# A decoder layer on eight cores: projection pieces behind the value products, weight loads timed anew, differential scores in pairs

## The chip, the cores and the metric

One Trainium2 chip, all 8 cores. Each core computes 2 of the 16 sequences and shares nothing with the others. The metric is the device time of the slowest core in microseconds (us); less is better.

## The reference, cut to what matters

```python
# x: (16, 2048, 1024) f32; one layer
proj = x @ w_in                      # q, k and v of both mixers, 24 gates, 2048 merge gates
# mixer A, native sparse attention, 8 heads in 2 groups: three branches
o_cmp, probs = compressed_attention(q_nsa, k_cmp, v_cmp)      # 127 compressed blocks
idx  = select_blocks(probs, S)                                # top 8 of 32 blocks of 64 keys
o_slc = selected_attention(rope(q), rope(k_s), v_s, idx)
o_win = window_attention(rope(q), rope(k_w), v_w)             # 512 keys back
y_a = g0 * o_cmp + g1 * o_slc + g2 * o_win
# mixer B, differential attention, 4 heads, causal
a = softmax(q1 k1) - lam * softmax(q2 k2);  y_b = rmsnorm(a @ v_df) * (1 - lambda_init)
merged = sigmoid(gm0) * (y_a @ w_a) + sigmoid(gm1) * (y_b @ w_b)
h = layer_norm(alpha * x + merged @ w_o)
out = layer_norm(alpha * h + (silu(h @ w_gate) * (h @ w_up)) @ w_down)
```

## The kernel before, in words

Each core runs its two sequences one after the other, each in stages: x transposed into `xT` (x), the projections of mixer A and its compressed keys (np), mixer A's attention (na), mixer B's attention (da), the merge (mg), the output projection with the first layer norm (wo), the feed-forward block (ff). The stages x, np, na and ff end in a barrier of all engines; da, mg, wo and ff run into each other. All engines' programs are written out by hand, with semaphores (`tick` sets a point, `at` is waited for). There is no scheduler: what stands first in an engine's queue runs first.

**Mixer A's attention (na)** is a list of 248 steps per sequence (`nsa_steps`). A step is up to two PSUM banks of scores, 128x1024 at most. At step n TensorE writes scores(n) into banks 0 and 1 or 2 and 3 in turn (L863), having waited for the exponential of step n-2; then the transposes and the value products of step n-3 (`turns`, `values`: L880 for compressed blocks, L883 for the others). ScalarE takes one exponential a step (L959), GpSimd masks its diagonal parts (L986 to L994), VectorE closes each head's branch with the softmax division and frees the accumulator bank. Into these steps TensorE also gets the projections that mixer B needs, as 56 tiles of 8 matmuls of 512 columns in bank 7, cut into pieces of 1 to 3 matmuls, one piece a step (`fill`): tiles 0 to 15 are mixer B's values (weights `wdv`, L923), 16 to 55 its queries and keys (`dwbuf`, L931). ScalarE copies a finished tile out (`dp_copy`, L1149 to L1158), and the next tile's first piece waits for that copy. Of tiles 16 to 23 VectorE makes the rotary part (`turn_rotary`: L635 to L639), in its own queue ahead of the closings of the step that stands 3 before the tile's last one.

**Mixer B's attention (da)** is a list of 144 steps per sequence (`diff_steps`). Its scores have 64 rows on each side of the difference: two matmuls on different halves of TensorE's rows, into two banks (L1173). Value products are 8 matmuls of 129 columns a step (L1189). Every three steps form a slot. A gate slot holds 8 matmuls of the merge's gates in parts of 3, 3 and 2 (L1203) and a tanh of ScalarE (L1261); a turn slot holds the transposes of a finished block (L1217) and ScalarE's copy of it (L1240). In this kernel a step's scores stand singly:

```python
for n in range(len(steps) + 3):
    if n < len(steps):
        scores(n)                 # waits for the exponential of step n - 2
        ...                       # a turn, or a gate's last part
    if n >= 3:
        values(n - 3)
    ...                           # a gate's other parts
```

When a block ends, VectorE copies its accumulators out (L1318) before the next block's first value products may write them, and later levels it (L1347), for which the turn waits.

**Feed-forward (ff)**: two halves of 11 columns of 128. The weights `wgub` rotate in three buffers and `WDN` holds one half's down weights, in 11 transfers. All are issued from GpSimd's queue (L1575, L1701). Half 0's first twelve tiles use columns 0 to 2; the thirteenth needs column 3, whose buffer comes free after the tenth.

Of the kernel before, what the change touches and what calls it, by code (L numbers as in the profile page):

```python
# [225 lines left out]
def nsa_steps(s):  # L226
# [3 lines left out]
    out = []  # L230
# [51 lines left out]
    for n, st in enumerate(out):  # L282
        st["key"] = (s, n)
    n = 8
    for m in range(56):
        if m == 24:
            n = next(k for k, st in enumerate(out) if st.get("unit") == units[4])
        if m == 16:
            n = 74
        k = 0  # L290
        for piece in ((2, 2, 2, 2), (2, 1, 2, 1, 2), (3, 3, 2))[0 if m < 16 else 1 if m < 24 else 2 * (m % 2)]:
            out[n]["fill"] = (m, k, k + piece)
            n, k = n + 1, k + piece
# [70 lines left out]
def emit(nc, es, known):  # L364
# [87 lines left out]
    gT = place("np1", "gT", [128, 4, 2, 128], BF16)  # L452
    region("np2", 191, 199)
    xh = [place("np2", f"xh{i}", [128, 256], F32) for i in range(4)]
# [337 lines left out]
    def pool_np(s):  # L792
# [23 lines left out]
        pool.dma_start(out=w2k[:], in_=D["w2k"], max_dma_last_dim=2048).then_inc(*land("w2k", s))  # L816
        pool.dma_start(out=w2v[:], in_=D["w2v"], max_dma_last_dim=2048).then_inc(*land("w2v", s))
        pool.wait_ge(*at("ke0", s))
        pool.wait_ge(*at("ke1", s))
# [26 lines left out]
    def pe_na(s):  # L846
# [91 lines left out]
        for n in range(len(steps) + 3):  # L938
            st = steps[n] if n < len(steps) else {"fill": None}
            if n < len(steps):  # L940
                scores(n)
                if st["fill"] and st["fill"][2] == 8:
                    fill(st)
            if n >= 3:
                turns(steps[n - 3])
                values(n - 3)
            if st["fill"] and st["fill"][2] < 8:
                fill(st)
# [3 lines left out]
    def act_na(s):  # L952
        steps = nsa_steps(s)
        for n, st in enumerate(steps):
            b = 2 * (n % 2)
            act.wait_ge(*at("nqk", (s, n)))
            if n >= NPT:
                act.wait_ge(*at("npv", (s, n - NPT)))
            act.activation(out=PT[n % NPT][:, 0:st["width"]],  # L959
                           in_=ps[:, b:b + 2, :].rearrange("p a b -> p (a b)")[:, 0:st["width"]], func=AF.Exp,  # L960
                           scale=0.125).then_inc(*tick("nexp", (s, n)))
            if st["fill"] and st["fill"][2] == 8:
                dp_copy(s, st["fill"][0])
        end_stage(act, "act", s, "na")

    def pool_na(s):
        steps = nsa_steps(s)
        pool.dma_start(out=wdv[:], in_=D["wdv"], max_dma_last_dim=2048).then_inc(*land("wdv", s))
        for i in range(3):
# [29 lines left out]
    def dve_na(s):  # L999
# [95 lines left out]
        for n, st in enumerate(steps):  # L1095
            done = steps[n + 3]["fill"] if n + 3 < len(steps) else None
            if done and done[2] == 8 and NTT <= done[0] < NTT + 8:
# [63 lines left out]
    def pe_da(s):  # L1161
# [58 lines left out]
        for n in range(len(steps) + 3):  # L1220
            kind, early_part = None, n >= 3 and steps[n - 3]["first"]
            if n < len(steps):
                scores(n)
                st = steps[n]
                kind = st["slot"][0] if st["slot"] else None
                if kind == "turn" and st["part"] == 0:
                    seventh(st)
                    turn(st["slot"][1])
                if kind == "gate" and (st["part"] == 2 or early_part):
                    gate(st)  # L1230
# [458 lines left out]
    def pool_ff(s):  # L1689
        for half in range(2):  # L1690
            for jj in range(11):
                if half or jj >= 3:
                    ff_weights(s, 11 * half + jj)
                if jj == 2:
                    if half:
# [139 lines left out]
```

## Time and profile before

| | |
|---|---|
| median of 3 runs | 2706.57 us |
| the profiled execution | 2706.47 us, its span 2704.9 us |
| TensorE matmul busy | 2412.9 us (89%) |
| VectorE, ScalarE, GpSimd busy | 1217.0, 1217.3, 797.9 us |
| na, first sequence | 154 to 488 us |
| da, first sequence | 488 to 705 us |
| ff's thirteenth tile, first sequence | starts at 949.28 us |

Busy time of TensorE counts overlapping matmuls once; a row's number is the whole time from its first start to its last end, so the rate of matmuls is read from the starts.

### The profile page before, as it was taken

Reading aid. Unit: us, or ns where it says so; the run is one execution under the profiler, and the core shown is the slowest. Engines: PE = TensorE matmul, PEld = TensorE weight load, DVE = VectorE, ACT = ScalarE, POOL = GpSimd, SP = SyncE. Lnnn points to the kernel's source line nnn. Section 1 sums busy time; section 2 is a strip of 40 time slices with the busy share of each in tenths; the row PEclk is TensorE's granted clock in tenths of the full one; section 3 lists DMA queues with packets and bytes.
Section 4 is the critical chain, followed back from the end, with each engine's and each line's share of the span. In section 5 each row is a group of like instructions: output and inputs, shape, how many; then the busy total and the mean of one; then the engine's idle time right before and its main releaser. Section 6 shows DMA issues by size and latency. Waiting matters only on the chain.

```text
span 2704.9 us, 48562 instructions; the slowest of 8 cores (2692.7 to 2704.9 us)
## 1 busy us (share of the span) xinstructions
PE 2412.9 (89%) x16264; PEld 1236.6 (46%) x16544; DVE 1217.0 (45%) x2616; ACT 1217.3 (45%) x1578; POOL 797.9 (29%) x1427
## 2 busy tenths in 40 slices
PE   4978788888998899999979788888889988999998
PEld 2445455444444344444435454544444443444443
DVE  3755652344556412212675555524445662122237
ACT  2358768777414411011533686777772152100112
POOL 1133442333106500100641444424330163001018
PEclk9989999999999999999989898999999998999999
DMA  9520111601304532141673201116103216314302
GB/s 191 72 29 2 17 21 15 89 10 13 75 9 94 90 47 32 20 63 24 156 152 54 29 6 19 21 13 86 13 9 82 53 42 90 39 16 59 39 16 117
DMA packets 177470, 136.84 MB, mean 51 GB/s; under 512 B 89168, under 2 KB 162000, under 8 KB 176720
## 3 DMA queue, kind: packets, MB, share of 16 engines
q0 software_dynamic: 158736, 70.14, 22.2%
q1 hardware_dynamic: 18496, 63.59, 7.5%
q8 instruction: 142, 2.33, 0.4%
q14 instruction: 96, 0.79, 0.1%
HBM read 183.38 MB, written 16.78 MB: 74 GB/s over the span
## 4 chain that ended last, share of the span: by engine, by line
PE 71%; DVE 10%; ACT 8%; issue 7%; DMA 2%; POOL 1%; DVEq 0%; ACTq 0%; POOLq 0%; another core or an unknown queue 0%; SPq 0%
PE ps L1624 11%; PE ps L1593 11%; PE ps L1598 11%; PE ps L567 8%; PE ps L1189 4%; PE ps L863 4%; ACT PT L959 4%; PE ps L1203 3%; PE ps L931 3%; PE ps L1509 3%; PE ps L1173 2%; PE ps L1392 2%; PE ps L1384 2%; PE ps L883 2%; DMA xf<-x 1%
## 5 line engine op out<-in xcount | busy, mean ns | idle before, releaser
L959 ACT ACTIVATE PT<-ps 128x1024 bf16<-128x1024 f32 (+2 forms) x496 | 456.9, 937 | 159.7 <-PE ps L863 148.9
L1638 ACT ACTIVATE sgt<-ps 128x512 bf16<-128x512 f32 x176 | 105.1, 597 | 632.5 <-PE ps L1593 632.5
L1662 DVE TENSOR_TENSOR AT<-ps,sgt 128x512 bf16<-128x512 f32 x176 | 121.8, 692 | 510.8 <-PE ps L1598 480.2
L1593 PE MATMUL ps<-h1T,wgub 128*128 128x512 bf16 x1378 | 335.5, 384 | 12.9 <-DMA wgub<-wgu 11.3
L1598 PE MATMUL ps<-h1T,wgub 128*128 128x512 bf16 x1380 | 331.5, 380 | 1.5
L1252 ACT ACTIVATE DT<-ps 128x1024 bf16<-128x1024 f32 (+1 forms) x288 | 276.4, 979 | 100.5 <-PE ps L1173 99.0
L1624 PE MATMUL ps<-WDN,AT 128*128 128x512 bf16 x1377 | 304.7, 379 | 1.6
L990 POOL TENSOR_SCALAR_AFFINE_SELECT PT<-PT 128x128 bf16<-128x128 bf16 x512 | 147.8, 312 | 345.0 <-ACT PT L959 344.2
L1593 PEld LDWEIGHTS ps<-h1T,wgub 128*128 128x128 bf16 x1408 | 138.4, 99 | 178.8 <-issue 19.1
L1598 PEld LDWEIGHTS ps<-h1T,wgub 128*128 128x128 bf16 x1408 | 138.3, 98 | 168.1 <-issue 3.7
L931 PE MATMUL ps<-xT,dwbuf 128*128 128x512 bf16 x576 | 177.8, 385 | 37.9 <-ACT QD L1158 17.3
L1624 PEld LDWEIGHTS ps<-WDN,AT 128*128 128x128 bf16 x1408 | 137.2, 98 | 162.8
L1575 POOL DMA_DIRECT2D wgub<-wgu x44 | 38.5, 876 | 556.9 <-PE ps L1598 442.9
L883 PEld LDWEIGHTS ps<-VSW,PT 128*128 128x128 bf16 x3296 | 155.7, 99 | 89.2 <-issue 23.6
L1189 PE MATMUL ps<-VD,DT 128*128 128x129 bf16 x2176 | 180.9, 224 | 8.3 <-DVE ac L1318 5.2
L883 PE MATMUL ps<-VSW,PT 128*128 128x65 bf16 x3296 | 175.3, 196 | 11.9 <-POOL PT L990 6.2
L863 PE MATMUL ps<-Tq,KE 96*128 96x512 bf16 (+3 forms) x640 | 174.1, 353 | 5.2 <-ACT PT L959 4.1
L1189 PEld LDWEIGHTS ps<-VD,DT 128*128 128x128 bf16 x2176 | 135.2, 99 | 73.8 <-issue 51.8
L567 PE MATMUL ps<-xT,wbuf 128*128 128x512 bf16 x627 | 143.4, 387 | 22.2 <-SPq L560 11.0
L1203 PE MATMUL ps<-xT,mwbuf 128*128 128x512 bf16 x464 | 134.4, 386 | 12.3 <-ACT gth L1261 7.5
L1318 DVE COPY ac<-ps 128x387 f32<-128x387 f32 (+1 forms) x96 | 43.5, 510 | 179.4 <-PE ps L1189 178.3
L1509 PE MATMUL ps<-WO,MT 128*128 128x512 bf16 x500 | 117.9, 390 | 0.8 <-issue 0.2
(193 smaller groups left out, 3398.1 us busy)
## 6 DMA issues: line engine op xcount, KB each, us to landing
wgub<-wgu POOLq DMA_DIRECT2D x44, 512.0 KB, 5.6
xf<-x SPq DMA_DIRECT2D x32, 512.0 KB, 5.1
z2acc<-x SPq DMA_DIRECT2D x32, 512.0 KB, 7.4
out<-z2acc SPq DMA_DIRECT2D x32, 512.0 KB, 2.7
WDN<-wdn POOLq DMA_DIRECT2D x44, 256.0 KB, 10.7
mwbuf<-wgm POOLq DMA_DIRECT2D x32, 256.0 KB, 4.8
wbuf<-wn POOLq DMA_DIRECT2D x20, 256.0 KB, 7.9
dwbuf<-wd POOLq DMA_DIRECT2D x20, 256.0 KB, 4.3
```

Of the source, the lines that this page charges most:

```text
L567: mm = pe.matmul(pb(bank)[0:width, :], lhsT=w[:, k, :], rhs=xT[:, k, tg * 512:(tg + 1) * 512], start=k == 0, stop=k == 7)
L863: mm = pe.matmul(pb(b + off // 512)[:, off % 512:off % 512 + c1 - c0], lhsT=left, rhs=right, start=True, stop=True)
L883: mm = pe.matmul(pb(acc)[:, 65 * qb:65 * qb + 65], lhsT=p_, rhs=VSW[:, kb, v0 + g, 0:65], start=opens and c == c0, stop=closes and c + 128 ...
L931: mm = pe.matmul(pb(7), lhsT=dwbuf[i][:, k, :], rhs=xT[:, k, tg * 512:(tg + 1) * 512], start=k == 0, stop=k == 7)
L959: act.activation(out=PT[n % NPT][:, 0:st["width"]], in_=ps[:, b:b + 2, :].rearrange("p a b -> p (a b)")[:, 0:st["width"]], func=AF.Exp, sc ...
L1189: mm = pe.matmul(pb(4 + i // 3)[:, i % 3 * 129:i % 3 * 129 + 129], lhsT=DT[n % NDT][:, p0:p0 + 128], rhs=VD[:, kb, st["H"], 0:129], start= ...
L1203: mm = pe.matmul(pb(7), lhsT=mwbuf[t % 4][:, k, :], rhs=xT[:, k, tg * 512:(tg + 1) * 512], start=k == 0, stop=k == 7)
L1252: act.activation(out=DT[n % NDT][:].rearrange("p (c q) -> p c q", c=2)[:, :, 0:w], in_=ps[:, b:b + 2, 0:w], func=AF.Exp, scale=0.125).then ...
L1509: mm = pe.matmul(pb(b + hf), lhsT=MT[:, kc, tt * 128:(tt + 1) * 128], rhs=WO[:, kc, hf * 512:(hf + 1) * 512], start=kc == 0, stop=kc == 7)
L1593: mm = pe.matmul(pb(b), lhsT=wgub[j % 3][:, k, 0:128], rhs=h1T[:, k, cs], start=k == 0, stop=k == 7)
L1598: mm = pe.matmul(pb(b + 1), lhsT=wgub[j % 3][:, k, 128:256], rhs=h1T[:, k, cs], start=k == 0, stop=k == 7)
L1624: mm = pe.matmul(pb(b + hf), lhsT=AT[:, jj, tt * 128:(tt + 1) * 128], rhs=WDN[:, jj, hf * 512:(hf + 1) * 512], start=jj == 0, stop=jj == 10)
```

## The change

Five edits.

1. In na every piece of a tile stands behind the step's value products; before, a tile's last piece stood ahead of them. ScalarE's copy moves from behind the exponential of the tile's last step to ahead of the next exponential, which is the same place in its queue.
2. The pieces start at step 0 and not at step 8: tiles 0 to 2 in two pieces of 4 matmuls, tiles 3 to 15 in four of 2. The value tiles then end at step 57 (before: 71), and tiles 16 to 23 start at step 76 (before: 74). VectorE's rotary part moves from 3 to 2 steps ahead of the tile's last step.
3. `wdv` is loaded in stage np and not at the start of na; three work tiles of np move in SBUF to make its place free.
4. In da the scores of two steps stand together, at every even step.
5. In ff the down weights are issued behind column 5 of `wgub` and not behind column 2, in both halves.

```diff
@@ nsa_steps
-    n = 8
+    def pieces(m):
+        if m < 3:
+            return (4, 4)
+        if m < 16:
+            return (2, 2, 2, 2)
+        return (2, 1, 2, 1, 2) if m < 24 else (3, 3, 2) if m % 2 else (2, 2, 2, 2)
+
+    n = 0
     for m in range(56):
         if m == 24:
             n = next(k for k, st in enumerate(out) if st.get("unit") == units[4])
         if m == 16:
-            n = 74
+            n = 76
         k = 0
-        for piece in ((2, 2, 2, 2), (2, 1, 2, 1, 2), (3, 3, 2))[0 if m < 16 else 1 if m < 24 else 2 * (m % 2)]:
+        for piece in pieces(m):
             out[n]["fill"] = (m, k, k + piece)
             n, k = n + 1, k + piece
@@ emit
-    region("np2", 191, 199)
+    region("np2", 158, 166)
@@ pool_np
         pool.dma_start(out=w2v[:], in_=D["w2v"], max_dma_last_dim=2048).then_inc(*land("w2v", s))
+        pool.dma_start(out=wdv[:], in_=D["wdv"], max_dma_last_dim=2048).then_inc(*land("wdv", s))
@@ pe_na
                 scores(n)
-                if st["fill"] and st["fill"][2] == 8:
-                    fill(st)
             if n >= 3:
                 turns(steps[n - 3])
                 values(n - 3)
-            if st["fill"] and st["fill"][2] < 8:
+            if st["fill"]:
                 fill(st)
@@ act_na
         for n, st in enumerate(steps):
+            if n and steps[n - 1]["fill"] and steps[n - 1]["fill"][2] == 8:
+                dp_copy(s, steps[n - 1]["fill"][0])
             b = 2 * (n % 2)
...
-            if st["fill"] and st["fill"][2] == 8:
-                dp_copy(s, st["fill"][0])
@@ pool_na
-        pool.dma_start(out=wdv[:], in_=D["wdv"], max_dma_last_dim=2048).then_inc(*land("wdv", s))
@@ dve_na
-            done = steps[n + 3]["fill"] if n + 3 < len(steps) else None
+            done = steps[n + 2]["fill"] if n + 2 < len(steps) else None
@@ pe_da
+            if n < len(steps) and n % 2 == 0:
+                scores(n)
+                scores(n + 1)
             if n < len(steps):
-                scores(n)
@@ pool_ff
-                if jj == 2:
+                if jj == 5:
```

## Rows read from the trace of the kernel before

**Rows 1.** The page: its chain by engine, and its row of `wgub` transfers (last: landing).

```profile
PE 71%; DVE 10%; ACT 8%; issue 7%; DMA 2%; POOL 1%; DVEq 0%; ACTq 0%; POOLq 0%; another core or an unknown queue 0%; SPq 0%
...
wgub<-wgu POOLq DMA_DIRECT2D x44, 512.0 KB, 5.6
```

**Rows 2.** Timeline around ff's thirteenth tile, both sequences (start, time, engine, line).

```profile
920.43 7.99 POOL L1701 DMA_DIRECT2D WDN<-wdn  x11 [6.22 <-DVE z2acc L1482]
936.24 0.90 POOL L1575 DMA_DIRECT2D wgub<-wgu  x1 [7.82 <-PE ps L1598]
...
949.28 3.57 PE L1593 MATMUL ps<-h1T,wgub 128*128 128x512 bf16 x8 [6.69 <-DMA wgub<-wgu]
...
2274.73 3.57 PE L1593 MATMUL ps<-h1T,wgub 128*128 128x512 bf16 x8 [4.62 <-DMA wgub<-wgu]
...
2278.10 3.16 PE L1598 MATMUL ps<-h1T,wgub 128*128 128x512 bf16 x8
```

**Rows 3.** Timeline of TensorE over two steps and a half of a gate slot.

```profile
588.04 0.39 PE L1173 MATMUL ps<-QD,KD 64*128 64x512 bf16 x2
588.36 0.63 PE L1189 MATMUL ps<-VD,DT 128*128 128x129 bf16 x8
588.83 0.81 PE L1203 MATMUL ps<-xT,mwbuf 128*128 128x512 bf16 x3
589.57 0.39 PE L1173 MATMUL ps<-QD,KD 64*128 64x512 bf16 x2
...
590.33 0.62 PE L1189 MATMUL ps<-VD,DT 128*128 128x129 bf16 x8
590.88 0.39 PE L1173 MATMUL ps<-QD,KD 64*128 64x512 bf16 x2
```

**Rows 4.** TensorE at a diagonal step, two score pairs back to back (384 and 128 columns).

```profile
600.21 0.39 PE L1173 MATMUL ps<-QD,KD 64*128 64x384 bf16 x4
```

**Rows 5.** ScalarE from a turn slot into a gate slot.

```profile
580.08 0.68 ACT L1240 ACTIVATE YB<-ps,gcol 128x512 bf16<-128x512 bf16 x1
580.69 2.86 ACT L1252 ACTIVATE DT<-ps 128x1024 bf16<-128x1024 f32 x3
...
586.56 0.59 ACT L1261 ACTIVATE gth<-ps 128x512 f32<-128x512 f32 x1
587.04 1.03 ACT L1252 ACTIVATE DT<-ps 128x1024 bf16<-128x1024 f32 x1
588.59 1.02 ACT L1252 ACTIVATE DT<-ps 128x1024 bf16<-128x1024 f32 x1 [0.52 <-PE ps L1173]
```

**Rows 6.** TensorE's waits in da, first sequence: us in total, times, longest.

```profile
PE ps L1217 <- DVE ydb L1347: 7.3, 4, 2.6
PE ps L1189 <- DVE ac L1318: 2.5, 6, 0.5
```

**Rows 7.** ScalarE in na: a value tile's four steps, and the last eight steps, without pieces.

```profile
243.49 1.04 ACT L959 ACTIVATE PT<-ps 128x1024 bf16<-128x1024 f32 x1
...
248.14 1.04 ACT L959 ACTIVATE PT<-ps 128x1024 bf16<-128x1024 f32 x1
...
477.34 7.48 ACT L959 ACTIVATE PT<-ps 128x1024 bf16<-128x1024 f32 x8
```

**Rows 8.** TensorE's waits between 254 and 323 us: us in total, times, longest.

```profile
PE ps L880 <- DVE r L1019: 3.3, 2, 2.4
...
PE ps L883 <- DVE ytmp L1084: 1.8, 1, 1.8
PE ps L880 <- DVE ysum L1038: 1.0, 1, 1.0
```

**Rows 9.** VectorE's timeline at the first rotary part.

```profile
261.44 0.69 DVE L635 TENSOR_TENSOR dtmpA<-draw,ropec 128x512 f32<-128x512 f32 x1 [4.93 <-ACT draw L1156]
...
264.80 0.42 DVE L1084 TENSOR_TENSOR ytmp<-ps,rg 128x256 f32<-128x256 f32 x1
```

**Rows 10.** TensorE in the first steps of na.

```profile
160.86 0.48 PE L880 MATMUL ps<-VC,PT 128*128 128x97 bf16 x4 [0.92 <-DVE ysum L1038]
```

## The prediction

> **What bounds the kernel now.** I read the page first, then the timeline at the places that the diff touches, then TensorE's waits there. The chain that ended last is TensorE for 71% [rows 1], so an edit is worth what it takes from TensorE's queue or from a wait in it; work of other engines counts only where TensorE waits for it. Three places follow. In ff TensorE stands still once a sequence for a weight tile [rows 2]. In da it alternates between 64-row scores and 128-row products, and the starts show what each alternation costs [rows 3]. In na it waits for the closings that stand behind VectorE's rotary parts [rows 8], and elsewhere for ScalarE's copies, which no edit shortens. All sums are made against the profiled execution, 2706.47 us (span 2704.9 and 1.6 around it), which is the median of the runs to 0.1 us.
>
> **The down weights (edit 5).** Column 3 of `wgub` is issued at 936.24, 15.8 us after the eleven `WDN` transfers began to be issued, and has them ahead of it in the same queue [rows 2]. The tile that needs it starts at 949.28 after 6.69 us of idle, so TensorE was ready at 942.6. The median `wgub` transfer lands 5.6 us after its issue [rows 1]: with `WDN` behind it, it lands at 941.8, 0.8 before the need. The idle goes, and with it the clock's fall: the tile's first 8 matmuls take 3.57 us where 8 x 0.216 is 1.73 (512 columns at 2.4 GHz are 0.213), so they ran at the 1.2 GHz level, and the next 8 did so in part in the second sequence, 3.16 us. Sum: 6.7 + 1.7 in the first sequence, 4.6 + 1.7 + 1.3 in the second = **16.0 us**. Bounds: 12, if the transfer takes 2 us more than its median, and 17. The moved transfers are issued behind column 5, at about 944 to 952; column 6 is wanted some 20 us later and `WDN` itself over 100 us later; in half 1 they move behind the twelfth of 44 tiles. What queues behind them in GpSimd's queue is one `wgub` issue; I cost it at nothing, and if that cover were gone it would be a wait of the kind just removed.
>
> **Paired scores (edit 4), the gain.** In [rows 3], scores to products take 0.32 us (588.04 to 588.36), of which 0.11 is beyond the columns; gates to scores 0.74 for three matmuls of 0.216, 0.09 beyond; products to scores 0.55 against 0.47 products to gates. A score group thus costs about 0.20 us to enter and leave. Two score pairs back to back, together 512 columns, span the same 0.39 us as one of 512 [rows 4], so nothing is paid between them. Pairing saves 0.19 us a pair. 144 pairs would give 27 us, if TensorE were never held by anything else.
>
> The Trainium skill speaks against this in "TensorE: Matmul & The Clock Gate", Part 3, The mechanism: a weight load overlaps matmuls in flight only where it goes to other rows. The second step's weights go to the rows that the first is using, so by that rule what a load costs ahead of the products, 0.11 us, stays exposed inside the pair too, and over half of the gain is gone. The trace does not agree in [rows 4]; one form of step is all that shows it.
>
> **Paired scores, what they cost.** The second scores of a pair wait for the exponential of step n-1, and two value products and a gate part are queued behind them. I walked TensorE and ScalarE through six steps with these durations: scores 0.32 alone and 0.55 for two; eight products 0.46, 0.55 before scores; gate parts 0.65, 0.65, 0.43; an exponential starts 0.55 after its scores (588.04 to 588.59) and one follows another by 0.92 (three span 2.86), a tanh adds 0.48 to the row and a turn's copy 0.6 [rows 3, 5].
> - Two gate slots: before 8.95 us (two of 4.47), after 8.38. The later exponential is always back 0.1 us or more before the second scores ask. Gain 0.57.
> - A turn in an even step: before 9.02, after 9.07. ScalarE with tanh, copy and exponentials sets the pace, and the pair waits 0.9 for it.
> - A turn in an odd step: before 7.71, after 8.13. TensorE reaches the pair 0.9 early, and the second scores hold products and a gate part that it would have done. Loss 0.42.
>
> Of the 15 turns of a sequence 8 are even, 4 odd, and 3 (steps 45, 81, 117) wait for VectorE's levelling, at most 2.6 us each [rows 6]: VectorE needs its 12 us from the end of a block whatever TensorE does, so what TensorE saves in those seven steps is waited out again. That leaves about 44 steps in pure gate slots: 44/6 x 0.57 = 4.2 gained, 4 x 0.42 = 1.7 lost. And where a block's last and the next one's first products lie inside a pair (last step + 4 odd), the scores that covered VectorE's copy are gone: six such waits are 2.5 us now [rows 6], of them four of 0.49 in turn slots grow by up to 0.3 each, 1.2 lost. Net 1.3 a sequence, **3 us** in all. Bounds: -12 (each of the 30 turns loses 0.4) and 27 (every pair saves). I take the value near the low end since it is counted slot by slot from the rows.
>
> **Pieces behind the value products (edit 1).** A tile's chain is: scores of its last step, their exponential, the copy, the next tile's first piece. Between them TensorE does one piece, two value products and one set of scores, in either order; the piece (2 matmuls, 0.43) ends well before the exponential (1.0) in both, and so does not delay the copy. Cost nothing; where the products wait for a mask the piece no longer covers it, at most 0.43 at some few of 56 tiles. I take 0.3 a sequence, bounds 0 and 2.
>
> **Earlier pieces (edits 2 and 3).** Steps 58 to 71 lose their pieces. A value tile's four steps take 4.65 us (243.49 to 248.14), four steps without pieces 4 x 0.92 to 0.94 (eight span 7.48), 3.74 [rows 7]: 0.91 a tile, 3.5 tiles, 3.2 us a sequence. The 28 matmuls that come into steps 0 to 7 take 6 us of TensorE, and there it is waiting: each compressed head's products wait for VectorE's closing of the one before, one head in about 2 us, of which some 0.9 is TensorE's idle (one of four such waits stands in [rows 10]). A step's scores (0.2 to 0.65), products and 0.86 of pieces just fill 2.0. Step 2 must wait for the first tile's copy, which I put at 0.3 late, and GpSimd without the `wdv` issue masks 0.9 sooner. Net nothing, bounds -1 and +1. `wdv` in np takes a slot of GpSimd's queue 50 us before the stage ends and lands long before step 0.
>
> **The rotary part one step nearer.** VectorE at 3 steps ahead takes closings that TensorE has finished only after it has waited for the tile's copy and spent 2.9 us on the rotary part: copy out at 261.4, closing's release at 265.2 [rows 9]. Between 254 and 323 us, where all eight rotary parts of a sequence lie, TensorE waits 3.3 + 1.8 + 1.0 = 6.1 us for such closings, in four places [rows 8]. After the change the parts stand at steps 78, 83, ... 113. The release comes 3.8 us after the copy, and the copy 1.5 us after its exponential began (0.92 + 0.6). By steps of 0.9 to 1.4 us, the closings at steps 83 and 89 are then late by about 1.2 and 0.6 and one by 0.2; the others stand ahead of their rotary part or are wanted later. 6.1 - 2.0 = 4.1 a sequence. Bounds 1 and 6.
>
> Na: 2 x (3.2 + 4.1 - 0.3) = **14 us**, bounds 4 and 20.
>
> **Sum.** 2706.5 - 16 - 3 - 14 = 2673.5; I say **2673**.
>
> **Rivals.**
> - *Every pair saves its switches.* For it: rows 3 show them everywhere. Against: turn slots run at ScalarE's pace. 2706.5 - 16 - 27 - 14 = 2649. Chance 0.08.
> - *The pair waits (slower).* If the later exponential is back only after TensorE asks in gate slots too (its margin in my walk is 0.1 us at one pair in three, and a tanh is 0.48), a wait takes the place of the switch. From a mean wait of 0.19 + 30/144 = 0.40 us a pair the kernel is slower than before; at 0.6 it is 144 x 0.41 = 59 slower in da: 2735. Chance 0.04.
> - *Na gives nothing*: the rotary stalls only move to other closings and the early pieces delay steps 0 to 7 by what 58 to 71 win. 2687. Chance 0.15.
> - *The weight tile is late anyway*, its transfer slow from something else than `WDN`. 2689. Chance 0.08.
> - *The weight load inside the pair is exposed*, 0.1 us in each of the 22 pure gate pairs a sequence and part of it elsewhere: and most of the 3 us in da is gone, with 2 more in turn slots. 2678. Chance 0.10. (This is the rule of the Trainium skill, "TensorE: Matmul & The Clock Gate", The mechanism, that was weighed above.)
> - The forecast has the rest, 0.55.
>
> **Numbers.** The range goes from 2650 (ff and na at their upper bounds, 37, and da at 20 of its 27) to 2692 (ff alone, 16, and the rest 1 to 2 slower than before; or the weight tile late and na at half). A measurement of this kernel tells about 2% from no change, so faster by over 2% is under 2652: the first rival and little else, 0.10. Slower by over 2%: 0.02. Within: 0.88.
>
> **What would show it.** Ff: no idle before the thirteenth tile, `wgub` landing in 5 to 7 us. Da: scores of four matmuls from one start, products 0.55 after it; gate slots of 4.2 us; waits of scores for the exponential, absent before, in turn slots; waits for VectorE's levelling as long or longer. Na: steps 58 to 75 at 0.92 to 1.0 us; waits for closings between 254 and 323 of about 2 us; copies at the same rhythm after 323. The prediction is wrong if da's length moves by more than 10 us a sequence either way, or if the first 8 steps of na take over 2 us longer.

## The result, and the profile after

The changed kernel takes 2690.39 us (median of 4 runs, 2689.47 to 2691.21), the kernel before 2704.85 and 2706.57 in two runs. The ratio is 0.9943 with a 95% interval of 0.9919 to 0.9967: faster by 0.6%, 15.4 us, within the 2% that counts as no change. The prediction was 2673, or 33.5 us less; not even half of that came. The time does lie in the stated range of 2650 to 2692, near its upper end. In some runs here the cores of a die have a lower granted clock and a longer time; every number below leaves those out.

One core does not show where the time went, as the cores differ by more than the effects. The table gives medians over the eight cores of each profiled execution, in us, first / second sequence. A stage that an edit doesn't touch moves by up to 1.5 us from one kernel to the next (da in the second sequence: 213.8 before, 214.8 and 215.3 in two kernels with the same da), so less than that is not a gain or a loss by itself.

| | before | after | change | predicted |
|---|---|---|---|---|
| na | 337.2 / 337.1 | 333.3 / 335.2 | -3.9 / -1.9 | -7 / -7 |
| da | 215.7 / 213.8 | 213.7 / 214.2 | -2.0 / +0.4 | -1.3 / -1.3 |
| wo's first product to the first down product | 242.0 / 242.0 | 236.5 / 236.7 | -5.5 / -5.3 | -8.4 / -7.6 |
| x, np, mg, down products, tail | | | within 0.8 | 0 |

**Ff.** The page of after: the group that waited for `wgub`, its transfers, and those of `WDN` (last: median landing). Then the timeline, as [rows 2]: the issue on GpSimd, TensorE's thirteenth tile in both sequences.

```profile
L1601 PE MATMUL ps<-h1T,wgub 128*128 128x512 bf16 x1408 | 335.6, 381 | 3.2 <-DMA wgub<-wgu 3.2
...
wgub<-wgu POOLq DMA_DIRECT2D x44, 512.0 KB, 6.6
...
WDN<-wdn POOLq DMA_DIRECT2D x44, 256.0 KB, 14.4
```

```profile
932.01 0.98 POOL L1583 DMA_DIRECT2D wgub<-wgu  x1 [22.36 <-PE ps L1606]
...
939.46 7.79 POOL L1709 DMA_DIRECT2D WDN<-wdn  x11
...
939.51 1.89 PE L1601 MATMUL ps<-h1T,wgub 128*128 128x512 bf16 x8 [1.46 <-DMA wgub<-wgu]
...
2260.62 1.67 PE L1601 MATMUL ps<-h1T,wgub 128*128 128x512 bf16 x7 [1.76 <-DMA wgub<-wgu]
```

The down weights stand behind the tile, as the edit says. The tile still waits 1.5 and 1.8 us on this core (core 4; it waited 5.6 and 5.6 before, and core 2 of [rows 2] 6.7 and 4.6), and its eight matmuls take 1.89 in place of 3.57: the clock no longer falls. Column 3's transfer, from issue to landing, took 8.6 to 13.0 us on the eight cores before and takes 5.5 to 7.3 after (first sequence).

**Da.** TensorE's waits in da's first sequence (us in total, times, longest), to be held against [rows 6]; then two of its stretches, as [rows 3, 4].

```profile
PE ps L1223 <- DVE ydb L1355: 7.9, 3, 2.9
PE ps L1179 <- ACT DT L1260: 7.5, 13, 1.0
PE ps L1195 <- DVE ac L1326: 5.5, 7, 0.9
```

The kernel before, the same wait for the exponential:

```profile
PE ps L1173 <- ACT DT L1252: 0.4, 2, 0.2
```

```profile
589.25 0.39 PE L1179 MATMUL ps<-QD,KD 64*128 64x512 bf16 x2 [0.98 <-ACT DT L1260]
...
599.73 0.61 PE L1179 MATMUL ps<-QD,KD 64*128 64x512 bf16 x4
600.27 0.63 PE L1195 MATMUL ps<-VD,DT 128*128 128x129 bf16 x8
```

Four score matmuls lead to products after 0.54 us, as forecast (0.55). The second scores of a pair wait for the exponential 13 times, 7.5 us, where there were 0.4 us before.

**Na.** Two kinds of transposes matter here. For the selection transposes VectorE first chooses the key blocks (`nsel`) and TensorE then turns the choice for the scores to come; for the y transposes VectorE closes a head's output (`ybf`) and TensorE turns that. The views show TensorE's waits between 254 and 323 us, against [rows 8]; then TensorE and VectorE at the selection transposes; then TensorE at the first y transposes among the rotary parts, with the VectorE queue that they wait for, against [rows 9].

```profile
PE ps L892 <- POOL PT L1000: 3.2, 2, 2.5
PE ps L940 <- ACT draw L1162: 2.9, 7, 0.5
PE ps L920 <- DVE ybf L1092: 2.1, 1, 2.1
PE ps L872 <- ACT PT L968: 1.7, 4, 0.7
PE ps L889 <- DVE ysum L1044: 1.0, 1, 1.0
```

```profile
247.54 0.23 DVE L1065 TENSOR_SCALAR nsel<-pn 128x128 bf16<-128x128 f32 x1
...
248.02 0.38 PE L910 MATMUL ps<-ident,nsel 128*32 128x128 bf16 x4 [1.38 <-DVE nsel L1065]
...
249.75 1.04 PE L872 MATMUL ps<-Tq,KE 96*128 96x512 bf16 x2
250.59 0.64 PE L892 MATMUL ps<-VSW,PT 128*128 128x65 bf16 x8
```

```profile
267.58 0.81 DVE L643 TENSOR_TENSOR dtmpA<-draw,ropec 128x512 f32<-128x512 f32 x1 [1.39 <-ACT draw L1162]
...
270.51 0.17 DVE L1025 RECIPROCAL r<-ps 128x4 f32<-128x4 f32 x1
...
271.59 0.59 DVE L1092 TENSOR_TENSOR ybf<-ysum,ytmp 128x256 bf16<-128x256 f32 x1
...
272.43 0.54 PE L920 MATMUL ps<-ident,ybf 128*128 128x128 bf16 x4 [2.07 <-DVE ybf L1092]
```

Closings cost TensorE 3.1 us here where it was 6.1, but at two places in na TensorE now comes too early for VectorE. At the selection transposes it waits 1.4 us, which before it didn't: it is faster because it has no pieces, VectorE's chain of choosing is not. At step 89 the y transposes wait 2.1 us for the closing of step 83, which stands behind the rotary part at 267.58. The times of the steps' exponentials say the same. Here and below a stretch of steps is given as the mean of the cores, since means add up: steps 0 to 58 take 0.5 / 0.9 us more than before, steps 58 to 76 take 1.9 / 0.8 less (predicted 3.2), steps 76 to 128 take 2.6 / 1.9 less (predicted 4.1), and after them 0.6 / 0.3 is lost again.

### The profile page after: what moved, and what is told of

It is laid out like the page before. It is cut to its first block, busy times and chain, and to the rows that moved or that the text cites. A ratio compares the mean times of both kernels' runs of the same rounds, so it can differ in the third digit from the quotient of the medians.

```text
span 2688.1 us, 48838 instructions; the slowest of 8 cores (2680.2 to 2688.1 us)
## 1 busy us (share of the span) xinstructions
PE 2414.0 (90%) x16544; PEld 1237.8 (46%) x16544; DVE 1216.8 (45%) x2616; ACT 1213.6 (45%) x1578; POOL 804.1 (30%) x1427
## 4 chain that ended last, share of the span: by engine, by line
PE 70%; DVE 10%; ACT 9%; issue 6%; DMA 2%; POOL 1%; DVEq 1%; ACTq 0%; POOLq 0%; SPq 0%
PE ps L1632 11%; PE ps L1601 11%; PE ps L1606 11%; PE ps L575 8%; PE ps L872 4%; ACT PT L968 4%; PE ps L940 3%; PE ps L1209 3%; PE ps L1195 3%; PE ps L1517 3%; PE ps L1179 2%; PE ps L1400 2%; PE ps L1392 2%; PE ps L892 2%; PE ps L932 1%
## 5 line engine op out<-in xcount | busy, mean ns | idle before, releaser
L1260 ACT ACTIVATE DT<-ps 128x1024 bf16<-128x1024 f32 (+1 forms) x288 | 268.9, 977 | 93.9 <-PE ps L1179 92.6
L940 PE MATMUL ps<-xT,dwbuf 128*128 128x512 bf16 x640 | 189.9, 382 | 32.9 <-ACT QD L1164 14.8
L1195 PE MATMUL ps<-VD,DT 128*128 128x129 bf16 x2176 | 169.7, 225 | 14.1 <-DVE ac L1326 11.4
L1209 PE MATMUL ps<-xT,mwbuf 128*128 128x512 bf16 x512 | 140.1, 387 | 8.5 <-ACT gth L1269 7.7
```

Of the source, the lines that this page charges most:

```text
L940: mm = pe.matmul(pb(7), lhsT=dwbuf[i][:, k, :], rhs=xT[:, k, tg * 512:(tg + 1) * 512], start=k == 0, stop=k == 7)
L1195: mm = pe.matmul(pb(4 + i // 3)[:, i % 3 * 129:i % 3 * 129 + 129], lhsT=DT[n % NDT][:, p0:p0 + 128], rhs=VD[:, kb, st["H"], 0:129], start= ...
L1209: mm = pe.matmul(pb(7), lhsT=mwbuf[t % 4][:, k, :], rhs=xT[:, k, tg * 512:(tg + 1) * 512], start=k == 0, stop=k == 7)
L1260: act.activation(out=DT[n % NDT][:].rearrange("p (c q) -> p c q", c=2)[:, :, 0:w], in_=ps[:, b:b + 2, 0:w], func=AF.Exp, scale=0.125).then ...
```

## The experiments

The first four kernels start from the kernel before: three split the change, and the fourth takes the early start of the pieces out of na's part. All others start from the changed kernel. Times of one or two runs are given as such, without a ratio.

**Edit 5 alone.**

```diff
-                if jj == 2:
+                if jj == 5:
```

> The kernel before with edit 5 alone (down weights issued behind column 5). The prediction's term is 16 us, 8.4 and 7.6 in the two sequences: 2690 us. The other reading, taken from the two traces: the stall before the thirteenth tile differs from core to core, the prediction sized it on the core with the largest one, and a rest of 1 to 2 us of waiting for the weight tile is left; then the median core gains 5.5 and 5.3 us between wo's start and the down products, and the time is 2693 to 2696.

Ratio 0.9966 (0.9954 to 0.9978): 9.2 us. The second reading holds in the time and in the rest of waiting, though the median core gains more than its 5.5 and 5.3. The time from wo's first product to the first down product is 234.9 / 235.8, 7.1 / 6.2 less than before on the median core; in the first sequence the three cores with the largest stalls gain 9.9 to 10.4, the three with the smallest 1.4 to 3.4. TensorE's waits of the kernel before around ff's start, cores 1 and 7:

```profile
core 1 of [0, 1, 2, 3, 4, 5, 6, 7], span 2692.7 us
...
PE ps L1593 <- DMA wgub<-wgu: 2.5, 1, 2.5
...
core 7 of [0, 1, 2, 3, 4, 5, 6, 7], span 2704.6 us
...
PE ps L1593 <- DMA wgub<-wgu: 7.0, 1, 7.0
```

By core, first sequence: 6.3, 2.5, 6.7, 2.9, 5.6, 4.5, 2.9, 7.0, mean 4.8; second: mean 4.1. The prediction read core 2, the one with the page, at 6.7. On each core the stall is what the landing of column 3 took beyond 6.0 to 6.1 us: 12.8 us on core 2, 8.6 on core 1. With edit 5 alone it lands in 5.5 to 7.5 us, which is too late on some cores even with nothing ahead of it in its queue: up to 2.2 us of waiting stay. The core that is slowest in a run is so partly because its stall was large.

**Edit 4 alone.**

```diff
-                scores(n)
+            if n < len(steps) and n % 2 == 0:
+                scores(n)
+                scores(n + 1)
```

> The kernel before with edit 4 alone (scores of two steps together). The prediction's term is 3 us: 2703.5 us, da 1.3 shorter in each sequence. If every pair saved its 0.19 us: 2679. If the pair cost more than it saves in turn slots: da longer than before. The traces of the whole change show da 2.0 shorter in the first and 0.4 longer in the second sequence; if that is the edit itself and not what na hands over, it comes out here again.

Two runs took 2704.4 and 2704.9, the kernel before beside it 2704.0 (median). Da 214.3 / 213.9: 1.4 shorter and 0.1 longer. The edit is worth nothing that the measured time can tell, and da comes out as in the whole change, so na hands nothing over to it. TensorE's idle time in da (gaps over 0.1 us, mean of the cores) rises from 21 to 29 us a sequence: what the pairs save of its queue, they give back in waits.

**Edits 1 to 3 alone**, and **edit 1 with the nearer rotary part, pieces where they were**:

```diff
@@ nsa_steps, against the kernel with edits 1 to 3
-        if m < 3:
-            return (4, 4)
...
-    n = 0
+    n = 8
...
-            n = 76
+            n = 74
```

> The kernel before with edits 1 to 3 alone (all that touches na). The prediction's term is 14 us: 2692.5. By the traces of the whole change na gives 3.9 + 1.9 = 5.8: 2700.5, and steps 69 to 70 take 3.1 us as there, because TensorE reaches the selection transposes before VectorE has chosen. If the gain needs the other edits, na is as long as before.

> The kernel before with edit 1 and the rotary part at 2 steps ahead, but the pieces at their old places (steps 8 to 71 and 74 on); wdv is loaded in np. The prediction's terms: 4.1 us a sequence from the rotary part less 0.3 for the lost cover, and steps 58 to 71 as before: 7.6 in all, 2699. Rival: edit 1 costs by itself (a last piece behind the products delays ScalarE's copy, and what waits for masks has no cover), and the closings held up by the rotary part only change places: na within 1 us of before in both sequences, 2706.

Edits 1 to 3: ratio 0.9984 (0.9968 to 0.9999), na 334.6 / 333.8, that is 2.6 / 3.3 shorter. With the pieces at their old places: 0.9978 (0.9967 to 0.9990), na 333.0 / 332.5, 4.2 / 4.6 shorter. So the rotary part, the order and the load of `wdv` gave all of na's gain, and the early start, with tiles 16 to 23 at 76, took 1.6 / 1.3 of it back. Steps 76 to 128 are 3.5 / 3.6 shorter here, close to the 4.1 less 0.3 of the forecast; the other 0.8 comes in steps 0 to 4, where GpSimd masks without the `wdv` issue ahead of it. Edit 1 costs nothing that shows: steps 24 to 58, which have the same pieces in both, take 42.1 / 42.2 us before and 42.2 / 42.2 with it.

**The selection transposes 3 steps later.**

```diff
-            out[n0 + (12, 21, 18)[min(u[2], 2)]]["selT"] = units[i + 1]
+            out[n0 + (12, 21, 21)[min(u[2], 2)]]["selT"] = units[i + 1]
```

> The changed kernel with the selection transposes of the fourth query block 3 steps later (step 69 of the list and not 66, in both head groups). If VectorE's chain of choosing is what takes the gain of steps 58 to 71 (the step at which TensorE meets it takes 3.1 us and not 1.7), 3 steps of 0.93 us are more than the 1.6 it waits, and steps 58 to 76 get 1.5 us shorter a sequence: na -3 in all, 2687. Rival: VectorE is behind with its whole queue there, and the wait only moves to the closings or transposes that follow: na as in the changed kernel, 2690.

Ratio 0.9932 (0.9917 to 0.9947), some 3 us faster than the changed kernel. Na 333.5 / 332.2: the same in the first sequence and 3.0 shorter in the second, where the expectation had 1.5 in each. Steps 58 to 72 take 13.6 / 13.3 us, where the changed kernel takes 15.3 / 16.0 and the kernel before 17.1 / 16.8: the forecast's 3.2 us a sequence are there, and 3.5 even. But steps 72 to 76 take 5.0 and not 3.8. TensorE and VectorE there:

```profile
249.46 0.40 PE L910 MATMUL ps<-ident,nsel 128*32 128x128 bf16 x4
...
251.52 0.38 PE L920 MATMUL ps<-ident,ybf 128*128 128x128 bf16 x4 [0.88 <-DVE Tq L1073]
...
249.96 1.41 DVE L1073 COPY Tq<-ps 32x512 bf16<-32x512 bf16 x4 [0.70 <-PE ps L910]
```

The wait for the choice is gone, and the y transposes, which write the same bank, wait for VectorE's copies of the selection. Of the 1.7 / 2.7 us that steps 58 to 72 gain against the changed kernel, 1.1 / 1.2 has moved there.

**Rotary parts behind the closings of their step.**

```diff
         for n, st in enumerate(steps):
             done = steps[n + 2]["fill"] if n + 2 < len(steps) else None
-            if done and done[2] == 8 and NTT <= done[0] < NTT + 8:
-                turn_rotary(done[0])
             if st["selT"] is not None:
...
                 else:
                     close_sel(k1)
+            if done and done[2] == 8 and NTT <= done[0] < NTT + 8:
+                turn_rotary(done[0])
```

> The changed kernel with VectorE's rotary parts behind the closings of the same step and not ahead of them. If the closing of step 83 behind the rotary part of step 83 is what TensorE waits for at step 89 (4.0 and 3.6 us where the kernel before takes 1.4), steps 76 to 128 get 2 to 2.5 us shorter a sequence: 2685.5. Rival: the rotary part starts later by as much, ScalarE's next raw copy waits for it, and the projection pieces behind that: na as long or up to 3 us a sequence longer.

Ratio 0.9925 (0.9906 to 0.9945). VectorE's timeline and TensorE's waits between 254 and 323 us:

```profile
267.67 0.43 DVE L1092 TENSOR_TENSOR ybf<-ysum,ytmp 128x256 bf16<-128x256 f32 x1
268.01 0.78 DVE L643 TENSOR_TENSOR dtmpA<-draw,ropec 128x512 f32<-128x512 f32 x1
```

```profile
PE ps L940 <- ACT draw L1162: 3.3, 7, 0.6
PE ps L892 <- POOL PT L1000: 2.5, 1, 2.5
PE ps L872 <- ACT PT L968: 1.7, 4, 0.7
PE ps L889 <- DVE ysum L1044: 1.6, 1, 1.6
```

On this core (core 1) the closing of step 83 (line 1092) ends at 268.1, where it ended at 271.4 in the changed kernel, and the 2.1 us wait for `ybf` has no row any more. TensorE's wait for the raw copies (`draw`), which the rival expected to grow, is 3.3 us where it was 3.2 on the same core. Steps 84 to 92 take 9.2 / 9.2 us, 3.3 / 3.2 less than in the changed kernel, and na is 331.5 / 331.7, 1.8 / 3.5 shorter.

**30 of the 72 pairs**: both steps in gate slots, no block's first products in the pair. And **the other 42**.

```diff
-            if n < len(steps) and n % 2 == 0:
-                scores(n)
-                scores(n + 1)
+            if n < len(steps) and n - 1 not in pairs:
+                scores(n)
+            if n in pairs:
+                scores(n + 1)
```

> The changed kernel with 30 of the 72 pairs of da left: those with both steps in gate slots and no block's first products in the pair. If the prediction's walk holds (a pair in pure gate slots saves 0.19, pairs at odd turns and first products lose), da is 2 us shorter than in the changed kernel in each sequence: 2686. If all of a block's saving is waited out at VectorE's levelling, da stays within 0.5 us: 2690. If the trace of the pairs is a gain everywhere (paired turns too), da is longer by up to 42 x 0.19 = 8 us a sequence.

> The changed kernel with the other 42 pairs of da and not the 30 picked ones. If gains and losses of pairs add up: 30 pairs gave 8.0 and 6.6 us against before and all 72 gave 2.0 and -0.4, so these 42 cost 6.0 and 7.0: da 221.7 and 220.8. If the losses are those of the prediction's walk (odd turns and blocks' first products, 2.9 a sequence): 218.6 and 216.7. If a part of the 30 pairs' gain is not their own but comes from what the other 42 hold up at VectorE's levelling, da is between before and that: 216 to 218.

The 30 pairs: ratio 0.9886 (0.9866 to 0.9905), 15 us faster than the changed kernel; da 207.7 / 207.2, which is 8.0 / 6.6 less than before. TensorE's waits in da, first sequence, and its granted clock (the column after the engines) in most of that stage:

```profile
PE ps L1223 <- DVE ydb L1361: 9.1, 7, 2.5
PE ps L1209 <- ACT gth L1275: 4.3, 13, 0.8
PE ps L1195 <- DVE ac L1332: 4.3, 7, 0.9
PE ps L1223 <- ACT gth L1275: 2.5, 9, 0.6
PE ps L1179 <- ACT DT L1266: 0.8, 4, 0.2
```

```profile
488.00:696.00 208.00, 186.57 (x1744) 104.65 (x1741) 93.10 (x254) 160.32 (x194) 76.90 (x140) 0.99 0.29 37
```

The wait for the exponential is 0.8 and not 7.5, idle time is at the old 21 us, and the clock on this core is 0.99. Is the gain the clock's? Over the eight cores the mean granted clock in da is 0.97 / 0.98 before and 0.98 / 0.98 with the 30 pairs: it rose by 0.01 in the first sequence and not at all in the second, where da is 6.6 us shorter all the same. So at most a part of the first sequence's gain is the clock's. The other 42 alone take 2703.3 us in one run, da 221.4 / 219.9: 5.7 / 6.1 longer than before. The expectation by adding up was 221.7 / 220.8, so gains and losses of pairs add up and belong to their places. Against the changed kernel the 30 were expected to give 2 us a sequence, and 6.0 and 7.0 came: the prediction's walk had priced the losses too low. Medians over the cores, mean of the sequences, us against before, in the changed kernel:

| two steps | change |
|---|---|
| gate slot, parts 1 and 2 (28, 64, 100, 136) | -0.30 |
| gate slot, parts 2 and 0 (26, 62, 98, 134) | 0.00 |
| steps 40, 76, 112 | -0.52 |
| the two after an odd turn (24, 60, 96, 132) | +0.31 to +0.40 |
| a turn's last part and a gate with a mask (32, 68, 104) | +0.42 to +0.54 |
| a turn and a block's first, step 48, 84, 120 | +0.86, +0.28, +0.54 |

**The ninth and tenth tile of ff swapped.**

```diff
-FF_HEAD = [(0, 0), (1, 0), (0, 1), (1, 1), (0, 2), (1, 2), (2, 0), (2, 1), (2, 2), (0, 3), (1, 3), (2, 3)]
+FF_HEAD = [(0, 0), (1, 0), (0, 1), (1, 1), (0, 2), (1, 2), (2, 0), (2, 1), (0, 3), (2, 2), (1, 3), (2, 3)]
```

> The changed kernel with ff's ninth and tenth tile swapped, so that column 0 is done one tile (3.46 us) earlier and column 3 is issued that much earlier. If the 1.5 and 1.8 us of waiting that are left before the thirteenth tile are the transfer's own 6.6 us against the 6.9 us that two tiles leave less issue and release, they go in the first sequence and in the second: ff 1.5 shorter each, 2687. Rival: the tile that moves forward needs the last 128 tokens of the layer norm and waits for them; then nothing or up to 1 us a sequence slower.

It took 2688.2 us in one run, between the 2687 expected and the 2690 of no gain, so the time decides nothing. Of its trace four cores can be read. On no core is there a wait for `wgub` any more, and on those four ff is 0.3 and 0.8 shorter on the median, not 1.5: in the changed kernel the mean of that wait over the cores is only 0.5 and 0.7 us. Again the expectation was sized on the slowest core, which had the largest. The rival falls: the last tokens' `h1T` is in time.

**Tiles 16 to 23 from step 74.**

```diff
-            n = 76
+            n = 74
```

> The changed kernel with projection tiles 16 to 23 from step 74 and not 76. The kernel before with edit 1 and the nearer rotary part at the old places has na 4.2 and 4.6 shorter than before; edits 1 to 3 together only 2.6 and 3.3, with 3.1 us lost between steps 84 and 92. If it is the two steps by which tiles 16 to 23 are late (rotary parts then stand at the closings of steps 83 and 89), that loss goes and na is 2 us shorter a sequence than in the changed kernel: 331.5 and 332. Rival: steps 58 to 71 without pieces bring TensorE up against VectorE anyway, and na stays at 333 to 335.

2685.3 us in one run; na 332.5 / 333.2. Steps 84 to 92 are 2.9 / 2.9 shorter than in the changed kernel, so the two steps by which these tiles were late did make the stall of step 89. Of this 0.8 / 2.0 is left at the end of na. Against the kernel with the pieces at their old places, the early start costs 1.6 / 1.2 by step 58 and wins 1.9 / 0.7 from there to step 76: nothing is left. That is what the forecast's 3.2 came to.

**All together**, with 33 pairs chosen by the time of each; in the second kernel the rotary parts stand ahead of the closings again and the tiles start at 74.

```diff
+        pairs = [4, 6, 10, 12, 14, 16, 18, 28, 30, 34, 36, 40, 50, 52, 54, 64, 66, 70, 72, 76, 86, 88, 90, 100, 102, 106,
+                 108, 112, 122, 124, 126, 136, 138]
```

> The changed kernel with the selection transposes 3 steps later, the rotary parts behind the closings, the ninth and tenth tile of ff swapped, and 33 pairs of da chosen by what each pair's two steps took in the changed kernel against before. If the single gains add up: na -1.0 and -1.4, -1.8 and -3.4; ff -0.5 and -0.8; da -6.1 and -7.2 as with the 30 pairs, and 1 to 2 more a sequence: 2690 - 22 - 3 = 2665 us. Rival: na's two gains are the same one, since both free VectorE ahead of step 92: 2669.

> As the kernel with all of these together, but the rotary parts ahead of the closings as in the changed kernel and tiles 16 to 23 from step 74. If the places (rotary parts against the closings of steps 83 and 89) are what counts and not which of the two stands first: na as with the rotary parts behind, 2666 us. If starting them 2 steps earlier puts them against other closings: na 2 us a sequence longer, 2670.

The first took 2663.5 us in one run (na 330.7 / 330.3, da 209.8 / 207.0), the second 2670.0 to 2672.8 in three, ratio 0.9879 (0.9861 to 0.9897), with na 332.4 / 333.0. The two gains of na add up: 2.8 and 5.3 us over both sequences by themselves, 7.5 together. Of the two ways to get the rotary parts out of the way the order behind the closings is 1.7 / 2.7 better than the earlier place. The choice of 33 pairs is no better than the rule of 30 (da 207.7 / 207.7 in the second); the expected 1 to 2 us did not come.

**Selection transposes 2 steps later**, and besides **no pieces of 4 matmuls**.

```diff
-            out[n0 + (12, 21, 21)[min(u[2], 2)]]["selT"] = units[i + 1]
+            out[n0 + (12, 21, 20)[min(u[2], 2)]]["selT"] = units[i + 1]
@@ the second kernel besides
-        if m < 3:
-            return (4, 4)
```

> The kernel with all four improvements together, but the selection transposes 2 steps later than in the changed kernel and not 3. With 3, step 73 to 74 takes 1.94 us and not 1.0, as the y transposes stand right behind the selection and wait for VectorE's copies of it out of the same bank; 2 steps (1.9 us) still cover the 1.6 us that TensorE waited for the choice. If that is all of it: steps 72 to 76 take 3.8 us and not 5.0, steps 58 to 72 stay at 13.7 to 14.0, na 1 us shorter a sequence: 2661. Rival: the wait for the choice comes back by as much, na as with 3 steps: 2663.

> The same kernel with all value tiles in four pieces of 2 matmuls, from step 0 on (the value tiles then end at step 63 and not 57). In the changed kernel steps 0 to 24 take 1.0 to 1.4 us more than in the one with the pieces at their old places. If that is the price of the pieces of 4 matmuls in steps 0 to 5: steps 0 to 8 get 0.6 shorter and 6 steps more with pieces at about 0.23 each take 1.4, na 0.8 longer. If the price is that of having any piece while the first heads' closings are waited for: steps 0 to 8 stay, and na is 1.4 longer.

The first took 2661.3, 2661.9 and 2665.0 us, ratio 0.9847 (0.9823 to 0.9871), which is 41 us below the kernel before, and 1% below the changed one. It has the lowest time here, but the kernel of 2663.5 and the next one's 2664.2 lie within its three runs. TensorE at the same place:

```profile
249.23 0.40 PE L910 MATMUL ps<-ident,nsel 128*32 128x128 bf16 x4
...
251.89 0.38 PE L920 MATMUL ps<-ident,ybf 128*128 128x128 bf16 x4 [0.40 <-DVE Tq L1073]
```

Steps 72 to 76 take 4.3 / 4.5 us, between 3.8 and 5.0, and the choice isn't waited for: the shared bank is the rest, and about half of it is left. The second kernel, 2664.2 us in one run, is 1.4 / 2.0 shorter by step 8 and 1.6 / 1.2 by step 24, then longer by 1.0 / 1.0 over the six steps that have pieces again, and even at the end (329.1 / 329.4 against 328.9 / 329.5). The ten kernels with pieces of 4 and the same first 24 steps differ among themselves by 0.5 / 1.2 us there. Held against all ten, the pieces of 2 are 1.3 to 1.8 shorter by step 24 in the first sequence and between 0 and 1.2 in the second. So the first pieces' size costs more than the expected 0.6 by step 8 and in the first sequence; how much of it stays in the second is not shown. What the larger pieces buy later is worth no more.

## Why the prediction was wrong, point by point

- **What bounds the kernel** held. Each of the three places it named had a gain of some size, each is TensorE's, and stages that the edits don't touch kept their lengths.
- **Down weights, 16 us**: the mechanism held, the idle went on half of the cores and shrank on the others, and with it the 1.2 GHz level; the size was off. It gave 10.8 in the change; alone it is 13.3 on the median core and 9.2 in the time. The step that failed is taking "6.7 + 1.7" and "4.6 + 1.7 + 1.3" from the slowest core as if all had it (the mean stall was 4.8 and 4.1), and the landing at "0.8 before the need" from a median of 5.6: column 3 lands in 5.5 to 7.5 us, and several cores still wait up to 2.2. The sign "no idle before the thirteenth tile" did not come.
- **Paired scores, 3 us**: measured 1.6 in the changed kernel, 1.3 alone. The walk held in its parts: a pair 0.54 (0.55); an odd turn costs 0.53 (0.42), an even one 0.00 (0.05), six steps of pure gate slots save 0.51 (0.57). What it had too low is the losses elsewhere, a turn's last part before a masked gate and a block's first products: the 42 pairs lose 5.7 / 6.1, where it had 2.9. And it had the good pairs' gain too low, 4.2 where the 30 give 8.0 / 6.6. The two errors cancelled, so that the sum came near is luck. The rule of the Trainium skill, "TensorE: Matmul & The Clock Gate", Part 3, The mechanism, would have left a load exposed inside the pair; 599.73 to 600.27 is 0.54 for 2 x 0.216 and 0.11, so one and not two such parts is paid here.
- **Earlier pieces, 3.2 a sequence**: this failed; 1.9 / 0.8 came between steps 58 and 76. The count of TensorE's time was right (13.3 to 13.6 us for steps 58 to 72 once nothing holds them). It took for granted that TensorE alone sets the pace there. VectorE's chain from the fourth closing to the choice was at its limit, unseen, since TensorE was never early enough to wait for it. "Net nothing, bounds -1 and +1" for the first steps is right at step 8 (+0.4 / +0.5) and at its upper bound at step 24 (+0.5 / +1.0). Inside it the size of the first pieces counts, which it had as a sum of columns only: with pieces of 2 the first eight steps are 0.9 / 0.9 shorter than before, and without any 0.8 / 0.8. So pieces of 2 are free there and pieces of 4 are not. It also left out that the pieces raise the clock there, as the last section shows.
- **Rotary part, 4.1 a sequence**: 3.5 / 3.6 with the tiles at their old places, so right for the order. In the changed kernel 2.6 / 1.9. The failed step is "the closings at steps 83 and 89 are then late by about 1.2 and 0.6": the one of 83 is late for the y transposes queued three iterations on, by 2.1.
- **Pieces behind the products, 0.3**: no loss to be seen.
- **Rivals**: "na gives nothing" comes nearest as to what happened in na, though 5.8 us are left. "The weight tile is late anyway" holds in a small part. "Every pair saves" and "the pair waits" are both true, of different pairs.
- **Range**: that 2690.4 lies in it is luck. Its upper end was ff at its full 16 with nothing from na and da, and that is not what happened. The other sum given for that end, the weight tile late and na at half, comes to 2706.5 - 3 - 7 = 2696.5 and not 2692.

Sum, measured by stages: 10.8 + 1.6 + 5.8 = 18.2 on median cores; 15.4 in the time, as the slowest core of each execution counts (the median core's span is 17.5 shorter in the two profiled executions).

The 33.5 us were to be had, if not from these edits alone: the lowest kernels are 41 us below the kernel before, with da's pairs chosen. With the selection 2 steps later and the rotary parts behind the closings, na is 8.3 / 7.6 shorter than before, where the prediction had 7.0.

Not settled: why column 3's transfer lands after 8.6 us on one core and 13.0 on another in the kernel before, which is what makes the stall 2.5 or 7.0; no run here separates what else used the memory then.

## What to carry over

When a step gets shorter on the bounding engine, look for every point where that engine meets another one's chain, those that show no wait now above all: work out the margin there from the two timelines, not only the waits that are printed. Where an edit applies one pattern to many places, price it place by place and apply it only where it pays; here 30 pairs gave 14.6 us of da and the other 42 took 11.8. And read a stall on all cores before it goes into a sum.

## What the runs showed of the hardware that was not expected

**A wait in na can lower TensorE's clock for what follows.** Mean granted clock between 210 and 254 us (the number before the last two): core 1 of the kernel before, core 4 of the changed kernel, core 1 of the kernel with the lowest time.

```profile
210.00:254.00 44.00, 39.95 (x424) 23.42 (x422) 24.65 (x91) 36.42 (x44) 17.54 (x60) 1.00 0.01 2
```

```profile
210.00:254.00 44.00, 37.36 (x412) 22.30 (x410) 25.06 (x94) 36.12 (x43) 18.74 (x60) 0.96 0.01 2
```

```profile
210.00:254.00 44.00, 37.63 (x435) 22.79 (x433) 25.87 (x96) 37.76 (x45) 18.73 (x60) 1.00 0.01 2
```

The row at 249.75 above shows it in one place: after 1.38 us of waiting, two score matmuls and what follows them take 0.84 us (249.75 to 250.59), where the same two take 0.43 elsewhere (267.99 to 268.42 in the same core); that is the 1.2 GHz level. It is not the taking away of pieces that does it. The kernels with the selection transposes 2 or 3 steps later have as few pieces there, and all their cores are at 1.00 between steps 58 and 76. Of the changed kernel's sixteen passes (eight cores, two sequences) through these steps ten are at 0.91 and six at 1.00, and the ten take 19.6 / 20.0 us where the six take 18.8 / 19.0. Steps 84 to 92, with the wait of 2.1 us, take 11.5 us on the three passes at 1.00 and 12.5 to 12.9 on the thirteen at 0.86 or 0.87; with the rotary parts behind the closings there is no such wait, and all take 9.2. So the wait costs about 2.3 us and the clock, where it falls, 1.0 to 1.4 more. Why it falls on one core and not on another is not shown.

Over a longer stretch the changed kernel is no lower than the kernel before: between 254 and 323 us the median core has 0.95 before and 0.95 in the changed kernel, and 0.98 in the one with the lowest time.

**Work put into TensorE's waits raised its clock.** The first 13 us of na, core 1 of the kernel before, core 1 of the kernel with edit 1 and the pieces at their old places, core 4 of the changed kernel:

```profile
155.00:168.00 13.00, 7.97 (x49) 4.02 (x50) 4.46 (x19) 7.18 (x10) 7.65 (x16) 0.50 1.06 118
```

```profile
155.00:168.00 13.00, 8.41 (x50) 4.01 (x51) 4.56 (x18) 7.56 (x10) 7.68 (x16) 0.55 0.69 62
```

```profile
155.00:168.00 13.00, 11.08 (x80) 5.23 (x78) 4.95 (x19) 7.69 (x13) 5.58 (x14) 0.94 0.65 60
```

Over the eight cores, first sequence, it is 0.50 to 0.61 in the first two kernels and 0.87 to 1.00 with the early pieces, which stand where TensorE waited for each head's closing before. So 28 more matmuls, 6 us of columns at the higher level, made the first eight steps only 0.4 / 0.5 us longer than before: they stand in what were waits, and most of what is around them runs at the higher level. How much is due to which, no run here separates.
